# The causal mask of the prompt's attention scores, added by TensorE instead of VectorE

### What is the reference?

```python
def block_attend(q, k_rows, v_rows, valid):
    s = jnp.einsum('bhqd,bhqrd->bhqr', q, k_rows).astype(F32) * (ATT_HEAD_DIM ** -0.5)
    p = jax.nn.softmax(jnp.where(valid, s, NEG_SCORE), axis=-1)
    return jnp.einsum('bhqr,bhqrd->bhqd', p.astype(v_rows.dtype), v_rows)
...
    valid = block_ok[..., None] & (pos <= t[:, None, None])
```

### What does the change do?

After each score product TensorE adds the mask into the same PSUM region, as a product of a unit matrix and the mask, both in the rounded 32-bit format (F32R, one pass). VectorE's four additions of a pass and the wait behind them go. VectorE makes the two rounded copies once, before the first pass, and TensorE waits for them ahead of its first attention tile. To make room, the unrounded mask and a small weight tile (`wif`) move into a scratch tile.

```diff
-        cmask = sb("cmask", [P, P])
+        cmaskR = sb("cmaskR", [P, P], F32R)
+        identR = sb("identR", [P, P], F32R)
...
-        wif = sb("wif", [P, KT, 2 * MH])
...
+        cmask = scr[:, 0:P]
+        wif = scr[:, 1024:1024 + KT * 2 * MH].rearrange("p (k n) -> p k n", k=KT)
...
-                    last = mm(ps[:, b, c:c + (q + 1) * P], qT[r, q * P:(q + 1) * P], kT[r, 0:(q + 1) * P],
-                              start=True, stop=True)
+                    mm(ps[:, b, c:c + (q + 1) * P], qT[r, q * P:(q + 1) * P], kT[r, 0:(q + 1) * P],
+                       start=True, stop=False)
+                    last = mm(ps[:, b, c + q * P:c + (q + 1) * P], identR[:, :], cmaskR[:, :], start=False, stop=True)
                 last.then_inc(qk_done, 1)
...
+            pe.wait_ge(mask_rdy, 1)
             attention(0, False)
...
             def causal_max(e, t):
                 dve.wait_ge(qk_done, 2 * t + e + 1)
                 for q, b, c in ((3, 4, 0), (2, 5, 0), (0, 5, 384), (1, 6, 0)):
-                    own = ps[:, b, c + q * P:c + (q + 1) * P]
-                    last = tt(own, own, cmask[:, :], ALU.add)
-                chain(last)
-                for q, b, c in ((3, 4, 0), (2, 5, 0), (0, 5, 384), (1, 6, 0)):
                     last = v.tensor_reduce(mx[:, q:q + 1], ps[:, b, c:c + (q + 1) * P], AX, ALU.max)
...
             dve.wait_ge(consts, 3)
+            v.tensor_copy(identR[:, :], ident[:, :])
+            v.tensor_copy(cmaskR[:, :], cmask[:, :]).then_inc(mask_rdy, 1)
...
-                chain.loop(t, 2 * 1 + 2 * 1 + 5 * 1)
+                chain.loop(t, 2 * 1 + 5 * 1)
```

More of the change, by code:

```diff
@@ L340, in decoder_step @@
             sem(n) for n in ("gt_mm", "gt_ev", "g_mm", "g_dve", "g_act", "g_pe", "st_ev"))
+        mask_rdy = sem("mask_rdy")
         selc_rdy, qbc_mm, qbc_rdy, qk_done, smx, sexp, rinv_rdy, pnorm, pt_mm, pt_ev, pt4_ev = (
```

### What does the profiler show before the change?

The page is one execution under the profiler, slowest core; times in us unless marked ns, Lnnn a source line. Parts: engine busy times, 40 slices in busy tenths (PEclk is TensorE's granted clock), DMA queues, the critical chain, the costliest instruction groups (busy, mean ns, idle before and its releaser), DMA issues.

```text
span 729.5 us, 14742 instructions
## 1 busy us (share of the span) xinstructions
PE 684.8 (94%) x5012; PEld 609.7 (84%) x5012; DVE 474.2 (65%) x483; ACT 333.5 (46%) x726; POOL 430.7 (59%) x278
## 2 busy tenths in 40 slices
PE   1899999899998899999999999999999999999996
PEld 0578788688777668999999999998799998999974
DVE  0536589898999963995697587763345359444435
ACT  5546747447371335464464544613322224322643
POOL 4203564575776418599689688761764657666520
PEclk9999999989999988999999999999899999999999
DMA  8978369888898767377767667757565355832202
GB/s 311 343 243 249 108 167 288 250 248 267 250 299 248 243 183 241 93 234 212 232 209 220 191 199 235 215 187 209 142 184 162 101 158 174 256 93 86 88 29 89
DMA packets 156904, 144.72 MB, mean 198 GB/s; under 512 B 7547, under 2 KB 115152, under 8 KB 156852
## 3 DMA queue, kind: packets, MB, share of 16 engines
q1 hardware_dynamic: 142984, 137.15, 62.6%
q10 hardware_dynamic: 13876, 7.02, 3.2%
HBM read 135.10 MB, written 9.11 MB: 198 GB/s over the span
## 4 chain that ended last, share of the span: by engine, by line
PE 60%; DVE 15%; issue 7%; SPq 6%; DMA 5%; ACT 4%; POOL 3%; DVEq 0%; ACTq 0%; POOLq 0%
PE ps L556 42%; DVE sb_arenaA L1833 5%; SPq L398 3%; PE ps L990 3%; SPq L399 2%; PE ps L822 2%; DVE sb_arenaA L1837 2%; DMA sb_arenaA<-in_cache_k 2%; PE ps L590 1%; POOL sb_arenaA L1595 1%; PE ps L930 1%; DMA sb_arenaA<-in_w_ada 1%; DMA sb_arenaB<-in_x_sample 1%; DVE sb_arenaA L1981 1%; DVE sb_arenaB L1981 1%
## 5 line engine op out<-in xcount | busy, mean ns | idle before, releaser
L1517 POOL TENSOR_TENSOR sb_wL<-sb_wraw,sb_wH 128x512 fp32r<-128x512 f32 (+1 forms) x168 | 224.1, 1351 | 191.2 <-ACT sb_wH L1020 174.3
L556 PE MATMUL ps<-sb_hH,sb_wH 128*128 128x260 f32 x1152 | 241.7, 292 | 5.2 <-POOL sb_wL L1517 3.0
L556 PE MATMUL ps<-sb_hH,sb_wL 128*128 128x260 f32 x1152 | 234.9, 286 | 0.0
L556 PE MATMUL ps<-sb_hL,sb_wH 128*128 128x260 f32 x1152 | 234.9, 286 | 0.0
L556 PEld LDWEIGHTS ps<-sb_hH,sb_wH 128*128 128x128 f32 x1152 | 181.3, 193 | 20.2 <-issue 17.7
L1020 ACT ACTIVATE sb_wH<-sb_wraw 128x512 fp32r<-128x512 f32 (+1 forms) x168 | 99.0, 612 | 190.7 <-PE ps L556 153.1
L556 PEld LDWEIGHTS ps<-sb_hL,sb_wH 128*128 128x128 f32 x1152 | 181.2, 192 | 0.0
L556 PEld LDWEIGHTS ps<-sb_hH,sb_wL 128*128 128x128 f32 x1152 | 180.7, 192 | 0.0
L1595 POOL TENSOR_TENSOR sb_arenaA<-sb_arenaA 128x2048 f32<-128x2048 f32 x28 | 101.5, 3629 | 2.1 <-DMA sb_arenaA<-in_cache_v 2.1
L1563 POOL TENSOR_TENSOR sb_arenaA<-sb_arenaA 128x2048 f32<-128x2048 f32 x11 | 53.2, 4838 | 37.4 <-DMA sb_arenaA<-in_cache_k 37.4
L1837 DVE TENSOR_REDUCE sb_arenaA<-sb_arenaA 128x2048 f32 (+1 forms) x32 | 72.8, 2284 | 3.8 <-DVE sb_arenaA L1833 2.0
(11 more groups left out here) (389 smaller groups left out, 959.0 us busy)
## 6 DMA issues: line engine op xcount, KB each, us to landing
sb_wraw<-in_w_in SPq DMA_DIRECT2D x64, 512.0 KB, 5.2
sb_arenaA<-in_cache_k SPq DMA_DIRECT2D x128, 256.0 KB, 3.1
sb_arenaA<-in_cache_v SPq DMA_DIRECT2D x128, 256.0 KB, 3.1
sb_arenaA<-in_w_ada SPq DMA_DIRECT2D x6, 2048.0 KB, 11.6
sb_arenaB<-in_state_C SPq DMA_DIRECT2D x8, 512.0 KB, 3.9
sb_wraw<-in_w_mlstm SPq DMA_DIRECT2D x8, 512.0 KB, 4.9
sb_wraw<-in_w_out SPq DMA_DIRECT2D x8, 512.0 KB, 3.8
sb_arenaB<-in_x_prompt SPq DMA_DIRECT2D x1, 2048.0 KB
```

The costliest lines, as they stand in the source:

```text
L556: last = mm(ps[:, 2 * s + a, 0:HALF], w[:, s, k, :], x[:, k, a * HALF:(a + 1) * HALF], start=(k == 0 and w is wH and x is xH), stop=(k == ...
L1517: tt(wL[:, j % 2, part], wraw[:, j % 4, part], wH[:, j % 2, part].bitcast(F32), ALU.subtract)\
```

### What were the times without the change?

| what | us |
|---|---|
| three runs | 732.22, 733.02, 738.63 |
| the profiled execution, its time | 732.04 |
| its span | 729.5 |
| TensorE busy in it | 684.8 (94%) |
| VectorE busy in it | 474.2 (65%) |
| ScalarE, GpSimd busy in it | 333.5 (46%), 430.7 (59%) |
| the eight passes, first to last mask addition | 66.3 to 210.0 |
| one mask addition on VectorE (of 32), median | 0.290 |

### What happened to the run time?

The edit cost 1.1% of the run time.

The kernel became slower: 739.48 us median of 10 runs (734.03 to 744.16) against 731.69 us of the kernel before, also 10 runs; the ratio is 1.0109, 95% interval 1.0072 to 1.0147. The profiled execution took 739.29 us, with a span of 737.6 us, 8.1 us more than before.

The account below looks back on a forecast made before the run. TensorE was taken to bound the kernel until about 141 us, then to 177 us VectorE's key work and key-page loads. From 733.0 us, 2.5 off for VectorE, 1.0 added for mask products and 0.2 for casts gave 731.7 us, range 727 to 736.

Parts of the forecast that it names:

- The price of a mask product: On TensorE: 32 products of 128 columns at 0.125 us each, like the transposes; 0.5 us a pass, 4 us in all.
- The overlap: Of the 2 us added to TensorE in four passes before 141 us, half counts as delay; nothing after 141 us.
- the prediction's own sum: Whole kernel: 733.0 - 2.5 (VectorE) + 1.0 (mask products on TensorE) + 0.2 (casts), about 731.7 us.
- The 2.5 us credited for VectorE: Mask additions off VectorE: 0.90 us a pass, two passes on the chain (1.8 us), part of a third; 2.5 us off.
- The counter-case: On TensorE: 0.30 us a mask product, 9.7 us all reaching the end, about 741 us; slower by over 1%: chance 0.07.

### Why was the prediction wrong?

The prediction was 731.7 us (727 to 736), no change; the kernel took 739.48 us, against 731.69 before. The main cause of the loss is that the mask products stand between the score products. There each costs 0.40 us of TensorE's time and not the 0.125 us of the prediction, and the granted clock in these passes is lower besides (0.92 against 0.96). With the same 32 products put side by side, so that a pass changes between the scores' weights and the unit matrix at two places and not four, the kernel took 732.41 us (ratio to before 0.9978, 0.9937 to 1.0019). How the 8 us divide between length and clock stays open.

- **The price of a mask product was the step that failed.** It was taken as 0.125 us, from a run of ten transposes against the same unit matrix. Those stand in a row and pay for no change. Between scores a product measured 0.26 us and lengthened the scores by 0.14 us each, 0.40 us in all: a pass took 3.9 us and not 2.36. Doubling a product's width added only 0.06 us, so the columns are a small part. Giving the products the scores' own 32-bit format left the scores as long and took 742.11 us, so the format is not the reason. Why the change costs this much is not shown; one row of the weight loads and two of the waits in the kernel after fit a load that starts late. The load: start us, us, what, idle before it; the waits: engine and line, what it waited for, us in total, times, longest:

```profile
114.08 0.19 PEld L672 LDWEIGHTS ps<-sb_cmaskR,sb_identR 128*128 128x128 f32 x1 [0.54 <-issue]
```

```profile
DVE ps L1818 <- PE ps L672: 28.6, 7, 9.9
...
PEld ps L672 <- issue: 15.4, 25, 1.5
```

  The score product ahead of this load began at 113.25 us, and the mask product behind it at 114.09: the load, at 114.08, did not come in while the score ran. The queue of weight loads stood idle like this ahead of 25 of the unit matrix's 32 loads, 15.4 us in all. The first line of the waits is the price on the other side: VectorE, relieved of its additions, waits 28.6 us for the products; for the scores alone it had waited 10.0 us before.

  The Trainium skill, "TensorE: Matmul & The Clock Gate", section "Step-by-step: what each phase is for", says that weight loads are pulled ahead of running products when their row groups don't conflict or when they go to the background weight buffer. The late load would fit a case where neither holds, but no run here shows which condition fails.

- **The granted clock was left out of the sum.** From 50 to 240 us it was 0.96 before and 0.92 after: 4% and 8% of 190 us, so some 8 us more were lost to it. With the mask products left out and, ahead of each pass, 13 dense products of 128x128 by 260 columns that take at least as long in all, TensorE was as full (188.17 of 190 us against 189.06), the clock was 0.96 and the kernel took 734.32 us (ratio 1.0023, 0.9983 to 1.0062, against 1.0109, 1.0072 to 1.0147 with the mask products). Within the kernel after, the fastest run (734.03 us) had a mean clock of 0.971 over the span and the slowest (744.16 us) one of 0.952. But the clock is not all of it: with the mask products in the scores' format a pass took 4.4 to 4.6 us at full clock, and the kernel was slower by 1.3% at a mean clock of 0.970 over the span, no lower than the 0.967 of the kernel before beside it. Nor does every low stretch come from the broken-up passes: in the first pass the clock stood at 0.50 with dense products too.

- **The overlap was judged nearly right, and this did not help.** The prediction let half of what is added to the first four passes reach the end, and nothing of what is added later. The fourth pass ended 12.7 us late: 4 x 1.6 = 6.4 us are about the products at full clock, the rest goes with the clock, which was 0.81 from 60 to 105 us against 0.96. The later passes added little, since TensorE had idle time there (13.8 us late at the end of the eighth), and 8.1 us reached the end. With the products side by side the fourth pass was 9.8 us late, the eighth 5.2 and the end 0.4 us; with dense products 11.6, 9.0 and 3.7 us. So in each of these profiled executions some 5 us of the eighth pass's delay did not reach the end. As an estimate, the prediction's own sum with a pass dearer by 1.6 us, half of four passes counted and no gain from VectorE, gives 735.1 us, from the 731.7 us measured before (731.7 + 3.2 + 0.2); the other 4.4 us fall to the clock and to what else the sum left out.

- **The 2.5 us credited for VectorE were not there.** With no mask added by any engine the kernel took 730.66 us (ratio 1.0017, 0.998 to 1.0053), so the relief and the casts together gain at most some 1.5 us; with mask products and VectorE's additions together it took 739.25 us, as much as without the additions. A stretch of the chain on VectorE was not a promise: other waits, for page loads or for TensorE, stand behind it. Which of them took up the gain was not measured by itself.

- **The counter-case came near, in part by luck.** The prediction named 0.30 us a product and 741 us as the strongest way to a slower kernel. Its price was of the right size, at 0.40 us. But it took the price for the product's own passes through the array, while the columns turned out cheap and the change dear; and it let all of 9.7 us reach the end, where 12.4 us and a lower clock were added and 8 us arrived.

### What carries over to other kernels?

Price a small matrix product by a row in which it stands between the same neighbours, not by a run of its own kind: here the same product cost 0.11 us behind another of its kind and 0.40 us between scores. If products of another shape must be added, try them side by side. And where TensorE is full, look at the granted clock of the stretch as well as at its busy time: here the one stood at 0.50 while the other read 100%.

### What was not expected of the hardware?

- The granted clock fell to 0.50 (1.2 GHz) while TensorE's row showed no idle time: 92 to 96 us, busy 4.00 of 4.00 us, after a pass of alternating score and mask products. Before the change, and with dense products at the head of an equally long pass, the same stretch had 1.00; with the mask products side by side it had 0.50 as well, so fewer changes did not save this one. The Trainium skill, "TensorE: Matmul & The Clock Gate", section "HAM oscillation — how this bites in real kernels", speaks of long idle gaps between groups of products; here the only gaps shortly before are 0.50 and 0.35 us (82 to 88 us), the same two stood there before the change, and the measurement decides. What brings the clock down here is not shown.
- The order of the same 32 products within a pass is worth about 1.3% (739.48 against 732.41 us; each by its ratio to its own runs of before, 1.0109 and 0.9978, which is 9.6 us).
- Twice the columns cost a rounded product 0.06 us (0.25 to 0.31 us). The Trainium skill, "TensorE: Matmul & The Clock Gate", section "Back-to-back issue gap", gives for a product by itself its columns divided by 2.4 GHz and a small fixed part, so 0.053 us for 128 columns more, an estimate from that page; the trace agrees.
